# Conditioning rows by way of DRAM, and the samples' up products spread over the last up blocks, in a hybrid decoder layer

### What does this kernel compute?

```python
mod = (jax.nn.silu(c) @ w_ada + b_ada).reshape(B, N_MOD, D)[:, :, None, :]
shift_m, scale_m, gate_m, shift_f, scale_f, gate_f = [mod[:, j] for j in range(N_MOD)]
h = rmsnorm(x, g_mix) * (1.0 + scale_m) + shift_m
proj = h @ w_in
...                       # retention heads and RG-LRU channels -> mix
x = x + gate_m * mix
h = rmsnorm(x, g_ffn) * (1.0 + scale_f) + shift_f
u = h @ w_up_conv
gv = h @ w_up_gate
uc, s_conv_ffn_new = causal_dwconv(u, s_conv_ffn, conv_ffn_w, conv_ffn_b)
f = (jax.nn.gelu(uc) * gv) @ w_down
x = x + gate_f * f
```

### What was edited?

For each of the four vectors, TensorE makes one product that puts the eight pieces of 128 numbers on eight partitions, in slots 4, 6, 8 and 10; ScalarE copies the 8x128 result; SyncE stores it to DRAM as 4 KB in one piece and later loads it into all 128 partitions (512 KB written). The products and copies of whole tiles go. The samples' up products are no longer one run after block 21: 6, 6, 5 and 5 of their 22 parts follow blocks 18, 19, 20 and 21, conv and gate part in turn.

```diff
+ROW_SLOT = [4, 6, 8, 10]
+def sp_row(e, G, B, S, r):
+    name, sem = (("gate_m", "d_gate"), ("sh_row", "d_frow"), ("gs_row", "d_frow"), ("gate_f", "d_gate"))[r]
+    e.wait_ge(S["d_row"], 16 * (1 if r == 0 else 4))
+    e.dma_start(out=B[name][:], in_=G["row_scr"][r].partition_broadcast(128)).then_inc(S[sem], 16)
+def sp_store_row(e, G, B, S, F, r):
+    e.wait_ge(S["free5"], F.up("5", "row", r))
+    e.dma_start(out=G["row_scr"][r].rearrange("(k p) -> k p", p=128), in_=row_cols(B)).then_inc(S["d_row"], 16)
 def sp_slot(e, G, B, S, F, tau):
...
+    if tau == 5:
+        sp_row(e, G, B, S, 0)
     if tau == 11:
+        e.wait_ge(S["hs"], NT - 4)
+        e.wait_ge(S["hh"], NT - 4)
+        sp_row(e, G, B, S, 2)
+        sp_row(e, G, B, S, 1)
         e.wait_ge(S["s_prod"], 1)
         sp_load_S(e, G, B, S, 0)
...
+    if tau in ROW_SLOT:
+        sp_store_row(e, G, B, S, F, ROW_SLOT.index(tau))
...
 def sp_ffn(e, G, B, S, F):
...
         if s == 0:
+            for bank in out_banks(NT - 1):
+                e.wait_ge(S["free" + bank], F.up(bank, "O", NT - 1))
+            sp_row(e, G, B, S, 3)
             sp_sample_ffn(e, G, B, S, F)
...
+def pe_row_t(e, B, S, F, tau):
+    if tau in ROW_SLOT:
+        r = ROW_SLOT.index(tau)
+        if r == 2:
+            e.wait_ge(S["gsf"], 1)
+            col = B["gsf"][:]
+        else:
+            e.wait_ge(S["free5"], F.up("5", "ada", 5 + 2 * r))
+            col = B["modT"][:, (2, 3, 4, 5)[r], :, 16]
+        pe_fill(e, S, F, "5", "row", r)
+        e.matmul(B["ps5"][0:8, 0:128], col, B["ident"][:], start=True, stop=True).then_inc(S["full5"], 1)
...
 def pe_bg(e, B, S, F, tau):
-    if tau == 4:
-        for half in range(2):
-            e.wait_ge(S["free5"], F.up("5", "ada", 4 + half))
-            pe_row(e, B, S, F, "32"[half], ("gm", half), half, lambda k: B["modT"][:, 2, k, 16:17])
...
-    if tau == 11:
-        for half in range(2):
-            e.wait_ge(S["free5"], F.up("5", "ada", 6 + half))
-            pe_row(e, B, S, F, "5", ("fsh", half), half, lambda k: B["modT"][:, 3, k, 16:17])
-        e.wait_ge(S["gsf"], 1)
-        for half in range(2):
-            pe_row(e, B, S, F, "5", ("fgs", half), half, lambda k: B["gsf"][:, k:k + 1])
...
 def pe_ffn_bg(e, B, S, F, s, m):
-    if (s, m) == (0, 15):
-        for half in range(2):
-            e.wait_ge(S["free5"], F.up("5", "ada", 10 + half))
-            pe_row(e, B, S, F, "5", ("gf", half), half, lambda k: B["modT"][:, 5, k, 16:17])
+    if s == 0 and m >= S_UP_FROM:
+        pe_s_up(e, B, S, F, m)
...
+S_UP_FROM = 18
+S_UP_BLOCKS = [(0, 6), (6, 12), (12, 17), (17, 22)]
+def pe_s_up(e, B, S, F, m):
+    if m == S_UP_FROM:
+        e.wait_ge(S["s_h2"], 1)
+        for bank in ("0", "1"):
+            pe_fill(e, S, F, bank, "su")
+    for n in range(*S_UP_BLOCKS[m - S_UP_FROM]):
+        for bank in ("0", "1"):
             w = up_group(B, n)[int(bank)]
             for kc in range(8):
                 i = e.matmul(B["ps" + bank][:, n * NS:(n + 1) * NS], w[:, n % 4, kc, :], B["s_hT"][:, kc, :],
                              start=kc == 0, stop=kc == 7)
-        i.then_inc(S["full" + bank], 1)
+            if n == NFF - 1:
+                i.then_inc(S["full" + bank], 1)
+def act_row_t(e, B, S, F, tau):
+    if tau in ROW_SLOT:
+        r = ROW_SLOT.index(tau)
+        e.wait_ge(S["full5"], F.up("5", "row", r))
+        if r >= 1:
+            e.wait_ge(S["d_row"], 16 * r)
+        e.activation(row_cols(B), B["ps5"][0:8, 0:128], AF.Copy).then_inc(S["free5"], 1)
```

More of the change, by code:

```diff
@@ L100 @@
        "d_w0", "d_w1", "d_w2", "d_w3", "d_wri", "d_wout"] + ["d_win%d" % j for j in range(6)]
-    + ["d_acc0", "d_acc1", "d_x1st0", "d_x1st1", "d_xr0", "d_xr1", "d_xr2", "d_xr3", "d_x1r", "d_out", "d_outT", "d_S", "d_So"]
-    + ["identb", "sp", "cst", "scT", "mods", "gsmh", "row", "sq", "rr", "hs", "he", "hh", "rs_in", "rs", "ret", "rot", "tg", "sqr",
-       "scan", "hc", "cat", "xci", "xcb", "bnd", "gsf", "xm"]
+    + ["d_acc0", "d_acc1", "d_x1st0", "d_x1st1", "d_xr0", "d_xr1", "d_xr2", "d_xr3", "d_x1r", "d_row", "d_gate", "d_frow", "d_out", "d_outT", "d_S", "d_So"]
+    + ["identb", "sp", "cst", "scT", "gsmh", "sq", "rr", "hs", "he", "hh", "rs_in", "rs", "ret", "rot", "tg", "sqr",
+       "scan", "hc", "cat", "xci", "xcb", "bnd", "gsf"]
     + ["s_sq", "s_lg", "s_red", "s_rs", "s_h", "s_xl", "s_qk", "s_xc", "s_qT", "s_qm", "s_krbf", "s_tg", "s_th", "s_la", "s_m", "s_hl", "s_vpe",
@@ L150, in declare @@
     dout("o_cfsT", [128, NFF, 2, NS])
+    d["row_scr"] = nc.dram_tensor("row_scr", [4, D], F32, kind="Internal").ap()
     d["x1_scr"] = nc.dram_tensor("x1_scr", [SEQ, D], F32, kind="Internal").ap()
@@ L578, in sp_sample_ffn, with row_cols @@
     e.dma_start(out=G["o_cfsT"][:, :, 0, :], in_=B["f_cs"][:, :, NS:2 * NS]).then_inc(S["d_cfs"], 16)
+def row_cols(B):
+    return B["s_sq"][0:8].rearrange("p a b -> p (a b)")
 def pe_program(e, B, S, F):
@@ L755, in pe_slot @@
         pe_O(e, B, S, F, tau - 5)
+    pe_row_t(e, B, S, F, tau)
     pe_retT(e, B, S, F, tau - 2, "6")
@@ L972, in pe_ffn @@
             pe_ffn_bg(e, B, S, F, s, m)
-        if s == 0:
-            pe_s_up(e, B, S, F)
         if s + 1 < NST:
@@ L1262, in act_slot @@
         act_square(e, B, S, F, tau + 5, B["h"][:])
+    act_row_t(e, B, S, F, tau)
     act_catr(e, B, S, F, tau - 2, "6")
@@ L1267, in act_bg @@
 def act_bg(e, B, S, F, tau, c):
[L1268 to L1271, removed]
     if tau == 9:
@@ L1288, in act_bg @@
         e.activation(B["s_m"][:], B["s_m"][:], AF.Sqrt, scale=-0.25, bias=B["quarter"][:, 0:1]).then_inc(S["s_m"], 1)
[L1289 to L1295, removed]
 def act_ffn(e, B, S, F, c):
@@ L1375, in act_ffn_bg @@
 def act_ffn_bg(e, B, S, F, s, m):
[L1376 to L1380, removed]
     if (s, m) == (0, 12):
         e.wait_ge(S["s_x1"], 1)
+        e.wait_ge(S["d_row"], 64)
         e.activation(B["s_sq"][:], B["s_x1"][:], AF.Square).then_inc(S["s_sq2"], 1)
@@ L1455, in dve_scale @@
     if T == NT:
-        e.wait_ge(S["free5"], F.up("5", "fgs", 1))
+        e.wait_ge(S["d_frow"], 32)
     e.wait_ge(S["rr"], T + 1)
@@ L1572, in dve_x1 @@
         if T == 0:
-            e.wait_ge(S["free2"], F.up("2", "gm", 1))
+            e.wait_ge(S["d_gate"], 16)
             e.wait_ge(S["full5"], F.up("5", "ada", 6))
@@ L1842, in dve_ffn @@
                 if T == 0 and cb == 0:
-                    e.wait_ge(S["free5"], F.up("5", "gf", 1))
+                    e.wait_ge(S["d_gate"], 32)
                 e.wait_ge(S["full" + bank], F.up(bank, "dn", n))
@@ L2014, in pool_shift @@
         e.wait_ge(S["full5"], F.up("5", "x", T - 1))
+    if T == NT:
+        e.wait_ge(S["d_frow"], 32)
     e.tensor_tensor(B["h"][:], xbuf(B, T)[:], B["sh_row"][:], ALU.add).then_inc(S["hh"], 1)
```

### Where does the old version spend its time?

The page is one execution under the profiler, slowest core; times in us unless marked ns, Lnnn a source line. Parts: engine busy times, 40 slices in busy tenths (PEclk is TensorE's granted clock), DMA queues, the critical chain, the costliest instruction groups (busy, mean ns, idle before and its releaser), DMA issues.

```text
span 951.1 us, 16171 instructions; the slowest of 8 cores (938.2 to 951.1 us)
## 1 busy us (share of the span) xinstructions
PE 826.7 (87%) x5202; PEld 408.9 (43%) x5202; DVE 559.0 (59%) x998; ACT 420.4 (44%) x713; POOL 322.3 (34%) x427
## 2 busy tenths in 40 slices
PE   0477787799798789889996899999999999999996
PEld 0343334455344434444443554444444444444442
DVE  0174666499989588766663322667426663366643
ACT  3135563688686575564332212444324443144310
POOL 4123236488568466673114022120331103300000
PEclk9998888899999988899998789999999999999999
DMA  7999608558643366699999944200242002430011
GB/s 151 192 195 197 140 1 136 131 134 174 146 128 111 114 178 175 168 165 155 198 261 174 180 100 101 73 27 1 62 119 67 23 1 67 97 126 1 1 34 79
DMA packets 51906, 108.94 MB, mean 115 GB/s; under 512 B 10336, under 2 KB 20208, under 8 KB 50544
## 3 DMA queue, kind: packets, MB, share of 16 engines
q0 software_dynamic: 19920, 53.22, 34.4%
q1 hardware_dynamic: 31904, 54.68, 17.6%
HBM read 124.60 MB, written 21.82 MB: 154 GB/s over the span
## 4 chain that ended last, share of the span: by engine, by line
PE 65%; DMA 12%; DVE 9%; issue 6%; POOL 4%; ACT 2%; DVEq 0%; SPq 0%; POOLq 0%; ACTq 0%
PE ps L996 16%; PE ps L964 14%; PE ps L968 14%; PE ps L661 7%; DMA sb_wada<-w_ada 5%; PE ps L831 4%; DMA sb_xr<-xp 2%; PE ps L674 2%; DMA sb_xt<-xp 1%; PE ps L638 1%; DMA x_scr<-sb_xr 1%; DMA sb_wg<-w_upg 1%; DMA sb_xe<-xp 1%; PE ps L1051 1%; DMA sb_s_S<-st_ret 1%
## 5 line engine op out<-in xcount | busy, mean ns | idle before, releaser
L964 PE MATMUL ps<-sb_hT,sb_wc 128*128 128x512 bf16 x704 | 167.8, 382 | 6.7 <-DMA sb_wg<-w_upg 6.7
L968 PE MATMUL ps<-sb_hT,sb_wg 128*128 128x512 bf16 x704 | 166.3, 379 | 0.0
L1812 DVE SCALAR_TENSOR_TENSOR sb_ac<-ps,sb_vfm,sb_ac 128x511 f32<-128x511 f32 (+1 forms) x176 | 131.9, 749 | 54.1 <-ACT sb_ac L1318 37.3
L661 PE MATMUL ps<-sb_win,sb_hT 128*128 128x512 bf16 x512 | 131.5, 416 | 0.7 <-DVE sb_m L1498 0.6
L964 PEld LDWEIGHTS ps<-sb_hT,sb_wc 128*128 128x128 bf16 x704 | 68.8, 98 | 89.4 <-issue 8.9
L968 PEld LDWEIGHTS ps<-sb_hT,sb_wg 128*128 128x128 bf16 x704 | 68.1, 98 | 84.8 <-issue 5.0
L996 PE MATMUL ps<-sb_wdn_hi,sb_aT 128*128 128x512 bf16 x448 | 103.4, 383 | 0.0
L1317 ACT ACTIVATE sb_ucar<-ps 128x2 f32<-128x2 f32 x88 | 15.2, 173 | 194.4 <-PE ps L964 194.4
L1846 DVE TENSOR_TENSOR sb_yt<-ps,sb_gate_f 128x512 f32<-128x512 f32 x32 | 21.7, 690 | 106.3 <-PE ps L996 60.3
L661 PEld LDWEIGHTS ps<-sb_win,sb_hT 128*128 128x128 bf16 x512 | 52.5, 106 | 70.3 <-issue 26.3
L2015 POOL TENSOR_TENSOR sb_h<-sb_xt,sb_sh_row 128x1024 bf16<-128x1024 f32 x26 | 64.4, 2478 | 50.4 <-DVE sb_xt L1459 35.4
(11 more groups left out here) (286 smaller groups left out, 1291.7 us busy)
## 6 DMA issues: line engine op xcount, KB each, us to landing
sb_wada<-w_ada POOLq DMA_DIRECT2D x12, 1024.0 KB, 18.2
sb_tab<-c_rope SPq DMA_DIRECT2D x16, 512.0 KB, 9.3
sb_xt<-x_scr SPq DMA_DIRECT2D x16, 512.0 KB, 3.6
yp<-sb_yt SPq DMA_DIRECT2D x15, 512.0 KB, 4.9
sb_win<-w_in POOLq DMA_DIRECT2D x6, 1024.0 KB, 57.1
sb_x1t<-xp POOLq DMA_DIRECT2D x12, 512.0 KB, 7.2
x_scr<-sb_x1t SPq DMA_DIRECT2D x12, 512.0 KB, 6.0
sb_yt<-x_scr POOLq DMA_DIRECT2D x12, 512.0 KB, 5.6
```

Source lines behind the costliest of these rows:

```text
L661: i = e.matmul(ps, hT[:, kc, cols(T % 4)], B["win%d" % j][:, kc, :], start=kc == 0, stop=kc == 7)
L964: i = e.matmul(B["ps" + bu][:, :], wc[:, c, kc, :], B["hT0"][:, kc, :], start=kc == 0, stop=kc == 7)
L968: i = e.matmul(B["ps" + bg][:, :], wg[:, c, kc, :], B["hT0"][:, kc, :], start=kc == 0, stop=kc == 7)
L1812: i = e.scalar_tensor_tensor(ac[:, sh:512], B["ps" + bu][:, 0:512 - sh], B["vfm"][:, o:o + 1], ac[:, sh:512], ALU.mult, ALU.add)
```

### How long did it take before?

| what | value |
|---|---|
| median of 3 runs | 954.86 us (953.05 to 1056.84) |
| profiled execution | 952.6 us, span of its slowest core 951.1 us |
| cores | 938.2 to 951.1 us |
| TensorE busy | 826.7 us, 87% of the span |
| VectorE, ScalarE, GpSimd busy | 559.0, 420.4, 322.3 us |
| DMA, mean | 115 GB/s, 108.94 MB in the profile's queues |
| chain of waits, by engine | PE 65%, DMA 12%, DVE 9%, issue 6%, POOL 4% |

### What was expected?

TensorE was taken to set the time in both stages touched, with a DMA wait between. Terms: -10.5 + 2 + 2 + 1.5 + 0.5 = -4.5 us from about 954 us, giving 949.5 us, range 942 to 957.

### What happened to the run time?

Change in run time: -0.7%.

The changed kernel took 948.73 us (median of 5 runs, 947.5 to 950.16), the kernel before 957.54 us beside it (median of 5). The ratio is 0.993 with a 95% interval of 0.9902 to 0.9958: faster by about 6.7 us, at least 4. One of the five runs before, 1056.84 us, was a slow execution, which the median counts and the ratio leaves out, so that the two medians alone would give 0.991. The profiled execution took 948.23 us; its cores span 941.1 to 946.7 us (before: 938.2 to 951.1).

The account below looks back on a forecast made before the run.

Parts of the forecast that it names:

- three sums for new waiting: Bank waits in slots 6, 8, 10: 2 us; state load in slot 11: 2 us; weights behind gate_f broadcast: 1.5 us.
- slot 4: Row products in slot 4, with nothing beside them on TensorE, removed: 3.76 us gained.
- slot 11: Four pairs of row products waiting through one bank removed, about 7 us; two broadcasts ahead of state load cost 2 us.
- slots 12 to 15: Tiles after the row products of slot 11: the prediction's sum has no term for them.
- the load of gate_f: Broadcast joining saturated DMA queues just before the weights TensorE waits for: about 1.5 us lost.
- the spread: Samples' up products lose two issue stalls, 4.7 us, but copy comes 4 to 5 us later: 0.5 us lost.
- Slots 6, 8 and 10: Next conditioning product waits until ScalarE empties the small product's bank: 0.7 us each, 2 us in all.

### Why was the prediction right in its total and wrong in several of its terms?

**The main cause.** The change is faster because of two gains of about the same size, each smaller than the time it took out of TensorE. With only the four rows changed the kernel took 0.9959 of the time before, with only the samples' up products spread 0.9973; together 0.993 (948.73 us). The removal of the row products was worth 5.6 us up to the first up block, and the change's own load of the fourth row, gate_f, gave most of that back: it held up the weights of the 17th up block (block 16, counted from 0), for which TensorE already waited before. With gate_f alone made by TensorE's products as before, and all else changed, these weights came 82.6 us after the first up block instead of 87.5, and the kernel took 946.07 us (0.9907).

The forecast was 949.5 us, 4.5 less than before; it entered the row products of slots 4 and 11, 3.76 and about 7 us, together as 10.5. Its three sums for new waiting (2, 2 and 1.5 us) were estimates, and no row that it named gives them. The stages, as means over the eight cores of each profiled execution, in us (kernels alike in a stage are taken together: the new rows stood in the changed kernel and three variants of it, the old ones in the kernel before and one variant):

| term | forecast | measured |
|---|---|---|
| slot 4 | -3.8 | -1.2 (36.9 to 35.7) |
| slots 5 to 10 | +2 | +1.7 (117.05 to 118.75) |
| slot 11 | -7 + 2 | -4.4 (33.3 to 28.9) |
| slots 12 to 15 | 0 | -1.9 (74.25 to 72.4) |
| slot 15 to the first up block | 0 | +0.3 (22.2 to 22.5) |
| first up block to the weights of block 16 | +1.5 | +4.8 (82.5 to 87.3) |
| those weights to the samples' down products | +0.5 | -3.0 (50.8 to 47.8) |
| sum | -4.5 | -3.7 |

The mean span of the cores over the timed executions fell by 4.0 us (947.3 to 943.3). So the total was met by luck, because errors of either sign cancelled: slot 4 and the load of gate_f cost 5.9 us more than forecast, the spread and slots 12 to 15 gave 5.4 more.

**Slot 11: right.** The forecast was 7 us of row products gone and 2 us of new waiting for the state load, which now stands behind two loads of rows. The products had taken 7.0 us on seven of the eight cores. The state load landed 17.4 us into the slot instead of 14.4, and TensorE waited 1.3 to 3.3 us for it, 2.3 on average over the cores (2.3 to 3.6 in the four kernels with the new rows).

**Slots 12 to 15: a gain put at nothing.** They ran 1.9 us shorter. TensorE's waits in them were no shorter (8.6 us with the old rows, 9.3 with the new), but its mean granted clock was 0.92 instead of 0.87, and it was busy for 62.8 instead of 65.4 us. Why the clock stayed up there no run isolated.

**Slots 6, 8 and 10: right in the sum.** 2 us, 0.7 in each slot, were allowed for the next conditioning product to wait until ScalarE has emptied the bank of the small product; 1.7 us were measured, but as 1.1, 0.4 and 0.2 us, of which 0.6, 0.3 and 0.2 were that wait.

**Slot 4: mis-sized.** The whole 3.76 us of row products, as the slowest core had them, were counted as gain; the stage fell by 1.2, in which two kernels that are alike up to there differ by 1.4. On core 5 the products had run at half clock and ended with the clock back up; without them the projections of tile 5 began at half clock instead. Timeline and windows (start:end, length, PE, PEld, DVE, ACT, POOL busy, granted clock, DMA share, GB/s), before, core 5:

```profile
171.50:175.30 3.80, 3.80 (x26) 3.74 (x23) 0.00 (x0) 0.60 (x1) 1.09 (x1) 0.50 0.98 185
...
177.40:181.20 3.80, 3.78 (x22) 1.91 (x23) 0.41 (x1) 3.67 (x5) 2.35 (x1) 1.00 0.00 0
...
177.42 3.61 PE L661 MATMUL ps<-sb_win,sb_hT 128*128 128x512 bf16 x16
```

and after, core 6:

```profile
173.00:176.00 3.00, 3.00 (x8) 1.03 (x7) 0.30 (x1) 2.97 (x4) 2.34 (x1) 0.50 0.32 59
176.00:179.00 3.00, 3.00 (x14) 1.27 (x13) 0.00 (x0) 2.82 (x4) 0.00 (x0) 0.72 0.60 217
```

On these cores the sixteen matmuls of tile 5 took 3.61 us before, at 1.00 of the clock (2.4 GHz), and 5.92 us after, beginning at 0.50 (1.2 GHz): 2.3 us given back. Over all cores and kernels they took 4.0 us on average behind the old rows, 3.61 on twelve of sixteen cores, and 5.4 behind the new, 4.5 at least: 1.4 us. The rest of the missing gain is that the products took 3.5 us on average, of which 3.1 show between the conditioning product and the projections, and that the conditioning product itself began 0.45 us later, which is less than those two kernels differ by. The Trainium skill's page "TensorE: Matmul & The Clock Gate" (What's actually happening) has the low level as the default, which the array's activity lifts; the trace agrees, with 0.50 after the idle stretch around the conditioning product and the rise behind the row products before. No run here put other work in the place of the products.

**The load of gate_f: mis-sized.** The load of 512 KB into saturated queues was forecast to hold the weights of block 16 back by 1.5 us; it cost 4.9 us there (87.5 against 82.6 us with that row made by products), and 3.4 us of mean span in the end (943.3 against 939.9). The place was right, the size was not. On the mean of the cores 3.7 of these 4.9 us lie in the longer landing of the weights (the first gate load took 14.9 instead of 11.2 us); the rest is a later issue, whose cause no run shows. On the slowest core the load took 19.5 us to land, and the 256 KB weight loads beside it took 15.4 and 17.9 us instead of 10.1 and 13.0 on the slowest core without it. At the 201 GB/s that the DMA engines moved on core 5 from 495 to 515 us before, its bytes alone come to 2.6 us, an estimate; why it cost more than them no run shows. Issued after those weights instead, it left them at 83.1 us, yet 2.9 us were lost between there and the samples' down products: the last down weights landed 41.0 us after the weights of block 16 instead of 38.0, and the state stores, for which the samples' chain waits, landed behind them. The Trainium skill's page "DMA: Bandwidth & Descriptors" (Queues, rings and completion order) says that each DMA engine takes turns among the queue rows that have work; the longer landing of weights on GpSimd's queue while SyncE's load ran agrees with that. As products this row cost nothing, as the forecast said: they stood within the wait, which ended 82.6 us after the first up block with them and all else changed, and 82.5 in the two kernels with the old rows.

**The spread: wrong in sign.** A loss of 0.5 us was forecast; from the weights of block 16 to the samples' down products it was 50.8 us before, 47.8 after the change and 47.9 with the spread alone. The stalls in the one long run of up products went as forecast: 5.7 us on average over the cores, none left. The later copy was right too: ScalarE copied the conv results 4.4 us later, counted from the weights. What failed was the assumption that the 13.5 us from the copy to VectorE's first product, in which two state stores land, would stay. On average it fell from 14.3 to 9.8 us, 9.1 with the spread alone. SyncE's timeline shows the two stores, before (core 5):

```profile
538.23 0.60 SPq L576 DMA_DIRECT2D o_cfsT<-sb_f_us  x1
538.93 8.35 SPq L578 DMA_DIRECT2D o_cfsT<-sb_f_cs  x1
```

and after (core 6):

```profile
540.94 0.59 SPq L603 DMA_DIRECT2D o_cfsT<-sb_f_us  x1
541.63 3.93 SPq L605 DMA_DIRECT2D o_cfsT<-sb_f_cs  x1
```

The second store's issue took 8.35 us before and 3.93 us after, and the stores landed in 11.0 and 12.6 us before, 6.7 and 8.7 after. The last down weights landed at 547.3 us before (506.0 + 41.3) and at 545.3 after (498.1 + 47.2): the earlier stores ran beside that load for 9 us, the later ones for 4. Over the 48 cores of the six kernels profiled, the first store landed 1.9 to 2.9 us after that load, whether it had been issued 1.4 or 10.9 us ahead of the load's landing. So the end of the stores went by the load and not by the copy, and VectorE began 43.1 us after the weights of block 16 before and 42.9 after; no run took the load away. The gain of 3 us is TensorE's: before, it came to the samples' down products 3.1 us after their activations were ready; after, it waits for them, 2.1 us on average, and begins 0.3 us behind them.

**What stays open.** By mean span of the cores the change gains 4.0 us, which the stages account for; the slowest core, which the time goes by, gains more. It stood 6.2 us above the mean in 21 executions before, 3.9 in 5 after, and 5.1 to 6.2 in the four kernels with one part put back or moved. No run says whether that difference is the change's doing or the start's, where the cores already lie up to 12 us apart; the interval of the ratio reaches from 4 to 9.4 us.

### What carries over to other kernels?

Before a product is turned into a load, look at what that stage waits for: three of these rows stood in TensorE's way and were worth moving, while the fourth stood inside a wait for weights, was free as products, and as a 512 KB load made that wait 5 us longer. Small matmuls are best put between large ones, where the stalls of 4.7 to 7.8 us in one run of 352 went to between 0 and 1.6, but the end is then set by the chain behind their results, here a copy and two stores, which landed only behind the last weights. When work is removed right after an idle stretch of TensorE, price the next matmuls at the low clock: 1.4 of 3.5 us went back this way on average, 2.3 on the cores shown.

### What did the runs show of the hardware that was not expected?

The stalls in the long run of small products come at a fixed distance. Timeline of TensorE, kernel before, core 4:

```profile
529.51 2.60 PE L1051 MATMUL ps<-sb_s_hT,sb_wc 128*128 128x16 bf16 x91 [2.80 <-issue]
531.96 1.11 PE L1051 MATMUL ps<-sb_s_hT,sb_wg 128*128 128x16 bf16 x36
535.96 3.56 PE L1051 MATMUL ps<-sb_s_hT,sb_wg 128*128 128x16 bf16 x128 [2.90 <-issue]
541.61 0.47 PE L1051 MATMUL ps<-sb_s_hT,sb_wg 128*128 128x16 bf16 x12 [2.08 <-issue]
```

Between stalls there are 91 + 36 = 127 and 128 matmuls, with as many weight loads some 256 instructions, which take about 3.6 us to run and are followed by 2.1 to 2.9 us of nothing. To each of the 17 stalls on the eight cores the trace has one 16 KB packet of a queue that loads instructions (44 such packets over the span of the slowest core), which began between 0.8 us before the stall's start and 1.5 us after it. The Trainium skill's page "Runtime: NRT & Kernel Launch" (Instruction fetch mechanics) has instructions arriving in blocks of 256 by DMA, the cost mostly hidden. The distance agrees; the cost does not: it was not hidden here, where the DMA engines were busy and the instructions short, and the measurement decides. With 96 small matmuls at most between blocks of 16 large ones the stalls were 0 in the changed kernel and 0.7 us on average in the kernel with the spread alone.

The run of small products also left TensorE at the low clock. Window from 538 to 548 us of core 5 (PE busy, granted clock, DMA share, GB/s), before:

```profile
538.00:548.00 10.00, 5.26 (x170) 0.50 1.11 182
```

and core 6 after:

```profile
538.00:548.00 10.00, 7.63 (x105) 1.00 0.84 130
```

Before, the clock was at 0.50 throughout, and the first fourteen matmuls of the down products, begun at 547.98 us, took 4.68 us; over the eight cores they took 4.2 to 5.6 us. After, the clock was at 1.00, and on six of the eight cores they took 3.18 us.
